# A mixture-of-experts trunk: the last expert's gate and up ahead of the last two downs, and the last down loaded in two halves

**Profile.** The page is one execution under the profiler, slowest core; times in us unless marked ns, Lnnn a source line. Parts: engine busy times, 40 slices in busy tenths (PEclk is TensorE's granted clock), DMA queues, the critical chain, the costliest instruction groups (busy, mean ns, idle before and its releaser), DMA issues. The chain is left out here.

```text
span 1529.0 us, 23597 instructions
## 1 busy us (share of the span) xinstructions
PE 1482.5 (97%) x9364; PEld 932.9 (61%) x9364; DVE 828.2 (54%) x1608; ACT 369.4 (24%) x724; POOL 257.5 (17%) x151
## 2 busy tenths in 40 slices
PE   8999999999999999999999999999999999999996
PEld 6877768665555555545588777685555555555443
DVE  2267763655555555454525587636555555555456
ACT  6335464300000000000163354732000000000002
POOL 3343332110000000000134331501000000000001
PEclk9999999999999999999999999999999999999998
DMA  6432146599999999999833321467999999999995
GB/s 211 100 97 69 42 165 274 221 400 421 425 421 424 421 425 421 424 422 425 331 110 84 84 68 28 172 282 317 390 424 422 424 421 424 421 424 421 425 422 229
DMA packets 105614, 463.83 MB, mean 303 GB/s; under 512 B 16514, under 2 KB 59778, under 8 KB 72480
## 3 DMA queue, kind: packets, MB, share of 16 engines
q1 hardware_dynamic: 98208, 449.14, 73.3%
q0 software_dynamic: 5952, 12.09, 2.1%
q10 hardware_dynamic: 1344, 1.05, 0.2%
HBM read 463.81 MB, written 6.29 MB: 307 GB/s over the span
## 5 line engine op out<-in xcount | busy, mean ns | idle before, releaser
L1817 PE MATMUL bank<-area 128*64 128x256 f32 x4096 | 459.6, 381 | 14.9 <-DMA area<-in_w_expert_up_dram 13.7
L1817 PEld LDWEIGHTS bank<-area 128*64 128x64 f32 x4096 | 288.6, 137 | 180.9 <-issue 25.1
L1157 DVE TENSOR_TENSOR xres<-xres,bank 128x512 f32<-128x512 f32 x512 | 316.5, 680 | 5.0 <-PE bank L1791 5.0
L1833 PE MATMUL bank<-area 128*64 128x512 f32 x1024 | 236.9, 605 | 7.3 <-DVE area L1437 2.4
L752 POOL DMA_INDIRECT area<-rows,gath x60 | 67.9, 1132 | 725.7 <-PE bank L1783 703.4
L1008 ACT ACTIVATE y_hi<-bank,slot_w 128x512 fp32r<-128x512 f32 x64 | 44.0, 688 | 580.8 <-PE bank L1833 580.8
L725 POOL TENSOR_TENSOR w_lo<-area,w_hi 128x1024 fp32r<-128x1024 f32 x55 | 135.1, 2458 | 274.1 <-ACT w_hi L825 274.1
L1415 DVE TENSOR_TENSOR area<-area,bank 128x256 f32<-128x256 f32 x64 | 26.9, 421 | 281.2 <-PE bank L1817 281.2
L1833 PEld LDWEIGHTS bank<-area 128*64 128x64 f32 x1024 | 68.8, 138 | 133.9 <-issue 111.4
L1631 PE MATMUL bank<-h_hi,w_hi 128*128 128x512 f32 x336 | 135.0, 402 | 0.0
L1636 PE MATMUL bank<-h_hi,w_lo 128*128 128x512 f32 x320 | 124.9, 390 | 0.0
(11 more groups left out here) (205 smaller groups left out, 1719.0 us busy)
## 6 DMA issues: line engine op xcount, KB each, us to landing
area<-in_w_expert_up_dram SPq DMA_DIRECT2D x64, 2048.0 KB, 26.0
area<-in_w_expert_gate_dram SPq DMA_DIRECT2D x64, 2048.0 KB, 24.9
area<-in_w_expert_down_dram SPq DMA_DIRECT2D x64, 2048.0 KB, 25.3
area<-in_w_in_dram SPq DMA_DIRECT2D x58, 512.0 KB, 3.8
area<-in_w_out_dram SPq DMA_DIRECT2D x4, 2048.0 KB, 10.9
rows<-area POOLq DMA_DIRECT2D x8, 512.0 KB, 3.2
area<-in_decay_dram SPq DMA_DIRECT2D x2, 1024.0 KB, 6.5
out_dram<-area SPq DMA_DIRECT2D x4, 512.0 KB, 2.9
```

Source lines behind the costliest of these rows:

```text
L1157: tt(xs, xs, bank[4 + i][:, :], ALU.add).then_inc(s_sa[i], 1)
L1817: last = mm(bank[i][SLOTS * half:SLOTS * (half + 1), 0:256], xT[:, c % 4, c // 4, :], w[:, i, c, 256 * half:256 * (half + 1)], start=(c == ...
L1833: last = mm(bank[into][SLOTS * half:SLOTS * (half + 1), :], hx[:, c % 2, c // 2, :], w[:, c, 512 * half:512 * (half + 1)], start=(c == 0), ...
```

**Timings so far.**

| | before |
|---|---|
| time, median of 3 | 1534.15 us (1532.0 to 1534.18) |
| profiled execution, its own time | 1530.88 us |
| profiled execution, span | 1529.0 us |
| PE busy | 1482.5 us (97%) |
| DVE busy | 828.2 us (54%) |
| ACT busy | 369.4 us (24%) |
| moved by DMA | 463.83 MB, mean 303 GB/s |

**Reference program.**

```python
D_MODEL, SEQ, DEPTH = 1024, 512, 2
N_GROUPS, EXPERTS_PER_GROUP, TOP_K_INNER = 4, 8, 2
N_EXPERTS, D_EXPERT = 32, 512

def hierarchical_moe(h, ...):
...
    def expert_block(args):
        xblk, e = args
        a = jax.nn.silu(xblk @ w_expert_gate[e]) * (xblk @ w_expert_up[e])
        return a @ w_expert_down[e]

    yb = lax.map(expert_block, (xb, blk_e)).reshape(P, D)
    out = jax.ops.segment_sum(yb * w_buf.astype(yb.dtype)[:, None], tok_buf, num_segments=N)
    return out.reshape(B, S, D)

def reference(x, ...):
    for layer in range(DEPTH):
        x = x + mixer(rmsnorm(x, norm_mix_w[layer]), w_in[layer], fox_forget_b[layer], w_out[layer])
        x = x + hierarchical_moe(rmsnorm(x, norm_ffn_w[layer]), ...)
    return rmsnorm(x, norm_final_w)
```

**Patch.** Gate and up of expert 31 are issued ahead of the down of expert 30, and TensorE works them off ahead of that down, which now goes into bank 1. The last down is loaded as two pieces of 1 MB with a semaphore each. TensorE, VectorE and ScalarE take the work of experts 30 and 31 in a new order: expert 29's last two tiles stay behind the down of expert 30, and all four tiles of expert 30 are spread behind the last down. The tables decay and rope share one semaphore instead of one each.

```diff
--- before.py
+++ after.py
@@ -452,7 +452,8 @@
         s_wo = [sem(f"w_out{i}_loaded") for i in range(2)]
         s_woh, s_wol = sem("w_out_hi_ready"), sem("w_out_lo_ready")
         s_mh, s_ml = sem("mixed_hi_ready"), sem("mixed_lo_ready")
-        s_decay, s_rope = sem("decay_loaded"), sem("rope_loaded")
+        s_tables = sem("decay_and_rope_loaded")
+        s_last_down = sem("last_down_second_half_loaded")
         s_fz = sem("forget_gate_abs_ready")
         s_fl = sem("forget_gate_ln_ready")
         s_ffc = sem("forget_sums_ready")
@@ -626,15 +627,15 @@
                 load_slab(layer, RAW)
                 if layer > 0:
                     sp.wait_ge(s_yf, layer * NE)
-                    sp.dma_start(at(DK0, RH * T), decay).then_inc(s_decay, 16)
+                    sp.dma_start(at(DK0, RH * T), decay).then_inc(s_tables, 16)
                     for i in range(4):
                         sp.wait_ge(s_sf[i], spread_use(layer - 1, NE - 1, NT - 1))
-                    sp.dma_start(at(CS0, 2 * T), rope).then_inc(s_rope, 16)
+                    sp.dma_start(at(CS0, 2 * T), rope).then_inc(s_tables, 16)
                 for n in range(RAW + 1, NU):
                     load_slab(layer, n)
                     if layer == 0 and n == 6:
-                        sp.dma_start(at(CS0, 2 * T), rope).then_inc(s_rope, 16)
-                        sp.dma_start(at(DK0, RH * T), decay).then_inc(s_decay, 16)
+                        sp.dma_start(at(CS0, 2 * T), rope).then_inc(s_tables, 16)
+                        sp.dma_start(at(DK0, RH * T), decay).then_inc(s_tables, 16)
                     if layer == 0 and n in (8, 10):
                         load_router(n // 2 - 4)
                     if layer == 0 and n in (12, 14):
@@ -663,16 +664,23 @@
                 load_rows(layer, 2, 2, 1)
                 load_down(layer, 2, 2)
 
-                def load_expert(e, slot):
-
+                def refill_gate_up(e):
                     for i, used in enumerate((s_gh, s_gu)):
                         sp.wait_ge(used, e + (layer * NE - RING + 1))
-                        load_rows(layer, e, slot, i)
+                        load_rows(layer, e, e % RING, i)
+
+                for e in range(RING, NE - 2):
+                    refill_gate_up(e)
                     sp.wait_ge(s_yf, e + (layer * NE - RING + 1))
-                    load_down(layer, e, slot)
-
-                for e in range(RING, NE):
-                    load_expert(e, e % RING)
+                    load_down(layer, e, e % RING)
+                for e in (NE - 2, NE - 1):
+                    refill_gate_up(e)
+                sp.wait_ge(s_yf, layer * NE + NE - 1 - RING)
+                load_down(layer, NE - 2, (NE - 2) % RING)
+                sp.wait_ge(s_yf, layer * NE + NE - RING)
+                last = wexp[(NE - 1) % RING][1].rearrange("p (b j) n -> p b (j n)", b=2)
+                for b, landed in enumerate((s_w[(NE - 1) % RING][2], s_last_down)):
+                    sp.dma_start(last[:, b, :], down_rows(layer, NE - 1)[:, b, :]).then_inc(landed, 16)
 
                 sp.wait_ge(s_yf, (layer + 1) * NE - 2)
                 if layer + 1 < DEPTH:
@@ -1003,17 +1011,19 @@
                     act.wait_ge(s_gh, layer * NE + e + 1)
                     nc.scalar.activation(sg, bank[0][:, 0:256], ACT.Silu).then_inc(s_sg, 1)
 
-                def high_part(e):
+                def high_part(e, found=3):
                     act.wait_ge(s_yf, layer * NE + e + 1)
-                    nc.scalar.activation(y_hi[e % 2][:, :], bank[3][:, :], ACT.Copy, scale=slot_w[:, e:e + 1]
+                    nc.scalar.activation(y_hi[e % 2][:, :], bank[found][:, :], ACT.Copy, scale=slot_w[:, e:e + 1]
                                          ).then_inc(s_yh, 1)
 
-                for e in range(NE - 1):
+                for e in range(NE - 2):
                     silu(e)
                     if e == 0:
                         act.wait_ge(s_wt, layer + 1)
                     high_part(e)
+                silu(NE - 2)
                 silu(NE - 1)
+                high_part(NE - 2, 1)
 
                 o = ov[layer]
                 act.wait_ge(s_more, layer + 1)
@@ -1254,7 +1264,7 @@
                         is_full(dve, s, layer)
                         tt(kT[:, s[1], :], bank[b][:, :], rows_rstd, ALU.mult).then_inc(freed[b], 2)
                         if s[1] == 0:
-                            dve.wait_ge(s_rope, 16 * (layer + 1))
+                            dve.wait_ge(s_tables, 32 * (layer + 1))
                             for v in (cos, sin):
                                 link(tt(v, v, rows_rstd, ALU.mult))
                     elif kind == "rg":
@@ -1317,7 +1327,7 @@
                         r, j = s[1], s[2]
                         b, n = result(s, layer)
                         if r == 0 and j == 0:
-                            dve.wait_ge(s_decay, 16 * (layer + 1))
+                            dve.wait_ge(s_tables, 32 * (layer + 1))
                         is_full(dve, s, layer)
                         tt(prob[r % 2][:, tblk(j):tblk(j) + T - P * j], bank[b][:, P * j:T], dk[:, r, 0:T - P * j],
                            ALU.mult).then_inc(freed[b], 2)
@@ -1425,9 +1435,6 @@
 
                 def hidden(e):
                     g = layer * NE + e + 1
-                    if e == NE - 1:
-                        for t in range(2):
-                            add_spread(layer, e - 1, t)
                     dve.wait_ge(s_sg, g)
                     dve.wait_ge(s_gu, g)
                     gated_product().then_inc(s_h, 1)
@@ -1435,20 +1442,19 @@
                         slot_weights(layer)
                     dve.wait_ge(s_hxf, g)
                     nc.vector.tensor_copy(at(HX0, 256), bank[2][:, 0:256]).then_inc(s_hx, 1)
-                    if e < NE - 1:
-                        take_input(e + 1)
+                    take_input(e + 1)
                     if e == 0:
                         is_taken(dve, ("table",), layer)
                     slot_one_hot(e, slot_tok[:, e:e + 1]).then_inc(s_oh, 1)
                     if e == 0:
                         further(layer)
-                    if e and e < NE - 1:
+                    if e:
                         for t in range(2):
                             add_spread(layer, e - 1, t)
 
-                def result_low(e):
+                def result_low(e, found=3):
                     dve.wait_ge(s_yh, layer * NE + e + 1)
-                    low_part(e, slot_w[:, e:e + 1]).then_inc(s_yl, 1)
+                    low_part(e, slot_w[:, e:e + 1], found).then_inc(s_yl, 1)
 
                 def expert(e):
                     hidden(e)
@@ -1469,8 +1475,18 @@
                         dve.sem_inc(freed[b], 1)
                         dve.sem_inc(s_more, 1)
                     expert(e)
-                hidden(NE - 1)
+                hidden(NE - 2)
+                g = (layer + 1) * NE
+                dve.wait_ge(s_sg, g)
+                dve.wait_ge(s_gu, g)
+                gated_product().then_inc(s_h, 1)
+                dve.wait_ge(s_hxf, g)
+                nc.vector.tensor_copy(at(HX0, 256), bank[2][:, 0:256]).then_inc(s_hx, 1)
+                result_low(NE - 2, 1)
                 for t in range(2, 4):
+                    add_spread(layer, NE - 3, t)
+                slot_one_hot(NE - 1, slot_tok[:, NE - 1:NE]).then_inc(s_oh, 1)
+                for t in range(4):
                     add_spread(layer, NE - 2, t)
 
                 o = ov[layer]
@@ -1826,9 +1842,11 @@
                         last = tr(bank[2][:, P * j:P * (j + 1)], hh[:, P * j:P * (j + 1)], ident)
                     return last
 
-                def down(slot, into=3):
+                def down(slot, into=3, halves=False):
                     w = wexp[slot][1]
                     for c in range(4):
+                        if halves and c == 2:
+                            pe.wait_ge(s_last_down, 16 * (layer + 1))
                         for half in range(2):
                             last = mm(bank[into][SLOTS * half:SLOTS * (half + 1), :], hx[:, c % 2, c // 2, :],
                                       w[:, c, 512 * half:512 * (half + 1)], start=(c == 0), stop=(c == 3))
@@ -1837,17 +1855,20 @@
                 def per(i):
                     return len(range(i, NE, RING))
 
+                def loads(e):
+                    return 16 * (layer * per(e % RING) + e // RING + 1)
+
+                def expert_gate_up(e):
+                    pe.wait_ge(s_xt, input_part(layer, e) - (e == 0))
+
+                    def ahead(part):
+                        pe.wait_ge(s_w[e % RING][part], loads(e))
+
+                    gate_up(e % RING, ahead, e == 0).then_inc(s_gu, 1)
+
                 def expert(e):
                     i, g = e % RING, layer * NE + e + 1
-                    loads = 16 * (layer * per(i) + e // RING + 1)
-                    pe.wait_ge(s_xt, input_part(layer, e) - (e == 0))
-
```

(30 more changed lines are left out.)

**Forecast.** The prediction took the end of each layer's experts as bound by TensorE, then VectorE. It summed 1534.15 + 2 x 4.3 = 1542.8 us, range 1538.5 to 1546, with slower at 0.92.

**After the run.** Run time went up by 0.7%.

| | before | changed |
|---|---|---|
| time, median of 4 | 1533.2 us (1532.0 to 1534.18) | 1543.28 us (1542.34 to 1544.03) |
| ratio to before, 95% interval | | 1.007 (1.0058 to 1.0082) |
| profiled execution, span | 1529.0 us | 1540.3 us |

The account below looks back on a forecast made before the run.

Parts of the forecast that it names:

- expert 30's eight additions to the residual rows stand on the path behind the last down: VectorE, end of each layer: all four tiles of expert 30 added (4.97 us) before y_lo of expert 31.
- the earlier loads would gain nothing: End of each layer: loading expert 31's gate and up earlier takes away no wait that sets the end.
- The waits that come in on TensorE, and the two spreads that leave it: TensorE ahead of the last down: 2 x 1.14 us leave, waits come in; last down ends 0 to 0.5 us earlier.
- the first layer pays as much as the second: First layer's end: next layer's first transposes wait for the additions, so the 4.3 us are paid again.
- 4.3 us per layer: Expert 31's additions at 1520.8 instead of 1516.24: 4.6 us later, less 0.3 for the earlier last down.
- the start of expert 30's additions: VectorE behind the last down, second layer: about 0.8 us after that down, at 1514.3.
- the last spread: TensorE, expert 31, between y_lo at 1519.2 and expert 31's additions at 1520.8.

**Why the prediction was right.**

The forecast was slower, by 8.65 us on 1534.15, to 1542.8; the measured times are 1533.2 and 1543.28 us, 10.1 us slower (ratio 1.007, 1.0058 to 1.0082). That the two final times lie only 0.5 us apart is in part luck: the growth was forecast 1.4 us too small, and the median of three that it was added to lay 0.95 us above the later median of four.

**The main cause: expert 30's eight additions to the residual rows stand on the path behind the last down, in both layers.** In the changed kernel's second layer they take 4.87 us (1520.22 to 1525.09), and only then does VectorE make the low part of expert 31's result (y_lo, at 1525.02), which stands behind them in its program. From the end of the last down to the first addition of expert 31 it takes 7.71 us instead of 2.43; in the first layer 7.59 instead of 2.42. With nothing changed in the kernel before but the place of expert 30's spreads and additions, it took 1542.11 us against 1532.03, a ratio of 1.0062 (1.0044 to 1.0079). So that move alone, without the new loads and the new order of gate, up and down, costs as much as the whole change.

**That the earlier loads would gain nothing was right.** The last weights that TensorE waits for in the kernel before are the up weights of expert 30, by 1.13 us in the first layer and 0.69 in the second; behind them it was busy almost without a gap, with the last down held by a copy on VectorE. In the changed kernel these waits are 0.66 and 0.69 us, and the last down is again released by that copy, 0.52 us after the matmul before it. In the kernel before with the spreads moved alone TensorE waited 0.69 and 0.91 us for expert 31's up; in the changed kernel gate and up of expert 31 run through in 7.13 and 7.36 us, but behind them stands a wait for expert 30's down, of 1.38 and 1.35 us. What the early loads do by themselves no run shows. Put back into one piece of 2 MB, with one semaphore for each table again, the kernel took 1542.92 us, and the way from expert 30's up to the first addition of expert 31 in the second layer 32.14 us instead of 32.13: the halving gains nothing.

**The waits that come in on TensorE, and the two spreads that leave it, balance as forecast.** They were put at 0.7 us for the turned input of expert 31, 1 us for the down of expert 30 and 0.5 us for the copy of the last hidden rows; they measured 0.78, 1.35 and 0.52, the last as before. The two spreads were put at 1.14 us each. The last down ends 0.16 us earlier after expert 30's up than before in the second layer (24.42 against 24.58 us) and 0.26 us in the first. The forecast was 0 to 0.5.

**That the first layer pays as much as the second was right.** The next layer's first transposes need the finished residual rows. They came 5.24 us later (768.53 against 763.29), 0.33 of which had arisen before the changed stretch.

**What was sized too low: 4.3 us per layer; it measured 4.9 (first layer) and 5.1 (second).** First, an error in the sum: the start of expert 30's additions was put at 1514.3, which already counts the last down as ending 0.3 us early, and the 0.3 us were then taken off once more; without this slip the sum is 4.6. Second, the forecast priced the last spread at the 0.8 us that it took before. In the second layer it took 1.29 us (1525.88 to 1527.17), since TensorE's granted clock had fallen to half by then. Behind these two stretches the same lower clock shows in the eight last additions, which took 5.21 us with a gap instead of 4.97. Of the 11.3 us between the two profiled spans, 0.9 us lie ahead of the first stretch and between the two (0.33 and 0.57); they were not traced to a cause and may be scatter between executions, whose times range over 1.7 us.

**About half of the loss was the placing; the rest is argued, not shown.** The additions of expert 30 came late in part because of where they were put, in part because its down now runs behind gate and up of expert 31 and ends 18.8 us after expert 30's up began instead of 9.4 (in the kernel before its down began at 1494.93 and ended at 1498.58). With all loads and the matmul order of the change kept, expert 29's last two tiles spread ahead of expert 30's down and expert 30's first two inside the last down, the kernel took 1537.61 us: 5.3 us better than the 1542.92 us on the same chip, but 5.6 us above before. The profiles say the same: 2.7 and 2.2 us per layer were won back, and 2.2 and 2.9 us stayed. That the rest is due to expert 30's result coming so late is read from the traces; no run removed it by itself. Nor was this the best placing there could be: in that kernel's second layer expert 30's y_lo was ready at 1512.82 and its spread began only at 1514.07, and expert 31's y_lo still stood behind all of expert 30's additions. No run tried these.

**What to carry to other kernels.**

At the end of a pipelined loop, in which the end of one iteration's work runs under the next, look at what stands behind the last matmul group on every engine and not at the last load: work that hid under the next iteration can cost its full length once it falls behind the last one, here 4.9 us of VectorE additions per layer. When an iteration's halves are swapped to bring loads forward, check first that the load is what ends last (here TensorE waited for the last one by 1.13 us in one layer and 0.69 in the other, some 24.5 us before the last down ended), and move the consumers of the delayed result into the idle time that the swap opens on the other engines. A loss of order leaves the busy times nearly alone, so it is found by comparing the distance between the same two events in both traces.

**What the runs showed of the hardware that was not expected.**

**TensorE's granted clock at the end.** The windows of the changed kernel behind the last down (stretch, its length, busy us of PE, PEld, DVE, ACT and POOL, PEclk as a share of 2.4 GHz, DMA share, GB/s):

```profile
1522.00:1523.00 1.00, 0.54 (x6) 0.18 (x4) 1.00 (x3) 0.00 (x0) 0.00 (x0) 1.00 0.00 0
1523.00:1524.00 1.00, 0.66 (x4) 0.15 (x4) 1.00 (x3) 0.00 (x0) 0.00 (x0) 0.68 0.00 0
1524.00:1525.00 1.00, 0.00 (x0) 0.00 (x0) 1.00 (x2) 0.00 (x0) 0.00 (x0) 0.50 0.06 16
```

It fell from 2.4 to 1.2 GHz between 1523 and 1524 us, after TensorE had waited 1.07 and 0.47 us for VectorE between short spreads, and about when the wait of 2.22 us began (1523.66); the pair of matmuls behind that wait took 0.79 us instead of 0.50. In the kernel before it fell too, but only at 1519, at its last pair of spreads. The Trainium skill, "TensorE: Matmul & The Clock Gate", Part 1, says that a clock gate passes all or half of TensorE's clock pulses according to how busy the engine has been recently; the trace agrees in this; which waits count, and how long they must be, it does not show. In the profiled run of the kernel before with the spreads moved alone, the clock fell at the end of the first layer as well, and the next layer's first work ran at half clock:

```profile
766.00:771.00 5.00, 4.36 (x13) 2.34 (x12) 2.43 (x5) 0.00 (x0) 0.00 (x0) 0.50 0.49 204
771.00:774.00 3.00, 3.00 (x13) 1.18 (x10) 2.54 (x5) 0.00 (x0) 0.00 (x0) 0.71 0.00 0
```

There expert 31's additions began 8.96 us behind the end of the last down; in the changed kernel's first layer it was 7.59 us, and the clock stayed at 2.4 GHz, though TensorE's two waits between the short spreads were alike (1.20 and 0.46 us against 1.07 and 0.46). The four executions of that kernel took longer the lower their mean granted clock was: 1539.86 us at 0.994, 1541.63 and 1542.59 at 0.991, 1544.84 at 0.988. So the same order of waits on TensorE can cost more in one execution than in another; that the other executions differ at this very place is not shown, for only one was profiled.

**A one-hot that took 1.74 us.** VectorE's comparison for expert 31's one-hot (L1434) takes 0.48 us at the median of its 64 executions in the changed kernel. At 758.10, in the first layer, it took 1.74, while GpSimd was splitting weights:

```profile
756.73 2.36 POOL L733 TENSOR_TENSOR w_lo<-area,w_hi 128x1024 fp32r<-128x1024 f32 x1 [59.20 <-ACT w_hi L833]
```

With the last down in one piece again the same comparison took 1.77 us beside the same GpSimd work; in the kernel before it stands at 754.98, GpSimd starts at 756.37, and it took 0.48. It delayed expert 30's additions there by about 0.15 us (0.91 us behind the last down instead of 0.76). The Trainium skill, "GPSIMD Engine Reference", section "Specifications", says that GpSimd shares its SBUF interfaces with VectorE and that some VectorE instructions contend for them; the trace fits this, though no run took the GpSimd work away.
